# First attention's preparation: index queries and scores by token halves, values between the halves, keys, two bias lines and first queries last

## The edit

Index queries are projected in pieces of 128 tokens instead of 256. For the later half of the tokens: gates, query pieces, and each pair of heads' scores one piece behind. Then the gates of the earlier half, the values' projection, and the earlier half in the same manner. The keys' projection, the bias lines 2 and 3 and the first two query heads come last on TensorE; line 1 stays with line 0 at the start, and line 0 is stored by itself. Bank numbers, semaphores and ScalarE's order follow. The split of the first query weights goes behind the first half's relus on ScalarE, and the lower parts behind each half's choice on VectorE. The load of the first query weights is issued earlier.

```diff
@@ -1660,20 +1661,23 @@
                 for i in range(2):
                     sp.dma_start(raw[:, 1 + i, :], wa[i]).then_inc(wa_in[1 + i], 16)
                 sp.dma_start(causal[:, :], t["causal"]).then_inc(c_in, 16)
+                load_q(sp, 0, 0)
                 sp.dma_start(raw[:, 3, :], wa[2]).then_inc(wa_in[3], 16)
                 sp.dma_start(ident[:, :], t["ident"]).then_inc(c_in, 16)
-                load_q(sp, 0, 0)
                 load_q(sp, 1, 1)
                 for i, name in enumerate(("ln_g", "ln_b")):
                     sp.dma_start(ln_cols[:, i, :], t[name][0, 1].rearrange("(p k) -> p k", k=KC)).then_inc(h_in, 16)
                 sp.dma_start(h[:, :, :], t["x"][0].rearrange("(a p) d -> p a d", p=P)).then_inc(h_in, 16)
-                sp.wait_ge(line_ev, 4)
-                sp.dma_start(lines_d.rearrange("g h m -> h g m"), lines[:, :, :]).then_inc(line_dram, 16)
+                sp.wait_ge(line_ev, 1)
+                sp.dma_start(lines_d[0], lines[:, 0, :]).then_inc(line_dram, 16)
                 sp.wait_ge(line_dram, 16)
                 for j in range(2):
                     sp.dma_start(bias_in_a[:, j, :, SEQ:LINE], bias_tile(0, 1, j, P)[:, 0]).then_inc(bias_in[j], 16)
                     sp.dma_start(bias_in_a[:, j, :, 0:SEQ], bias_tile(0, 1, j, SEQ)[:, 0]).then_inc(bias_in[j], 16)
                 sp.wait_ge(h_in, 48)
+                sp.wait_ge(line_ev, 4)
+                sp.dma_start(lines_d[1:].rearrange("g h m -> h g m"), lines[:, 1:, :]).then_inc(line_dram, 16)
+                sp.wait_ge(line_dram, 32)
                 sp.wait_ge(c_in, 32)
 
             @block.gpsimd
@@ -1682,81 +1686,124 @@
 
             @block.tensor
             def _(pe):
+                def line(g, bank):
+                    pe.matmul(psum[0:REL_HEADS, bank, 0:LINE], rel_tab[:, :], hot[:, g, :], start=True, stop=True).then_inc(line_mm, 1)
+
+                def head_gates(a):
+                    for k in range(KC):
+                        last = pe.matmul(psum[:, 6, a * IDX_HEADS:(a + 1) * IDX_HEADS], xT[:, k, a * P:a * P + P],
+                                         wk[:, k, P:P + IDX_HEADS], start=(k == 0), stop=(k == KC - 1))
+                    last.then_inc(wi_mm, 1)
+
+                def queries(a, c):
+                    if a == TC - 1 and c % 2 == 0:
+                        pe.wait_ge(wa_in[1 + c // 2], 16)
+                    if a == TC - 1 and c == 3:
+                        pe.wait_ge(line_ev, 2)
+                    wv = raw[:, 1 + c // 2, :].rearrange("p (k c) -> p k c", k=KC)
+                    for k in range(KC):
+                        last = pe.matmul(psum[:, 2 + c, a * P:a * P + P], wv[:, k, (c % 2) * P:(c % 2) * P + P], xT[:, k, a * P:a * P + P],
+                                         start=(k == 0), stop=(k == KC - 1))
+                    last.then_inc(qi_mm, 1)
+
+                def scores(a, c):
+                    pe.wait_ge(ki_ev, 1)
+                    pe.wait_ge(qi_ev, 4 * (TC - 1 - a) + c + 1)
+                    for hd in (2 * c, 2 * c + 1):
+                        n = IDX_HEADS * (TC - 1 - a) + hd
+                        wait(pe, s_relu, n - 1)
+                        r0 = IDX_HD * (hd % 2)
+                        pe.matmul(psum[:, n % 2, 0:P * (a + 1)], qiT[r0:r0 + IDX_HD, c, a * P:a * P + P],
+                                  kiT[r0:r0 + IDX_HD, 0:P * (a + 1)], start=True, stop=True).then_inc(s_mm, 1)
+
                 pe.wait_ge(rel_in, 32)
                 pe.wait_ge(neg_done, 1)
-                for g in range(1 + len(B_GROUPS)):
-                    pe.matmul(psum[0:REL_HEADS, 2 + g, 0:LINE], rel_tab[:, :], hot[:, g, :], start=True, stop=True)\
-                      .then_inc(line_mm, 1)
+                line(0, 7)
+                line(1, 5)
                 pe.wait_ge(x_in, 16)
                 pe.wait_ge(wa_in[0], 16)
                 wk = raw[:, 0, 0:KC * 136].rearrange("p (k c) -> p k c", k=KC)
                 for k in range(KC):
                     last = pe.matmul(psum[:, 0, 0:SEQ], wk[:, k, 0:P], xT[:, k, :], start=(k == 0), stop=(k == KC - 1))
-                last.then_inc(pre_mm, 1)
-                for c in range(4):
-                    if c % 2 == 0:
-                        pe.wait_ge(wa_in[1 + c // 2], 16)
-                    wv = raw[:, 1 + c // 2, :].rearrange("p (k c) -> p k c", k=KC)
-                    pe.wait_ge(line_ev, c + 1)
+                last.then_inc(ki_mm, 1)
+                def half_scores(a):
+                    queries(a, 0)
+                    for c in range(1, 4):
+                        queries(a, c)
+                        scores(a, c - 1)
+                    scores(a, 3)
+
+                head_gates(1)
+                half_scores(1)
+                head_gates(0)
+                pe.wait_ge(wa_in[3], 16)
+                wkv = raw[:, 3, :].rearrange("p (k c) -> p k c", k=KC)
+                for aa in range(TC):
                     for k in range(KC):
-                        last = pe.matmul(psum[:, 2 + c, 0:SEQ], wv[:, k, (c % 2) * P:(c % 2) * P + P], xT[:, k, :],
-                                         start=(k == 0), stop=(k == KC - 1))
-                    last.then_inc(pre_mm, 1)
-                for a in range(TC):
-                    for k in range(KC):
-                        last = pe.matmul(psum[:, 1, a * IDX_HEADS:(a + 1) * IDX_HEADS], xT[:, k, a * P:a * P + P],
-                                         wk[:, k, P:P + IDX_HEADS], start=(k == 0), stop=(k == KC - 1))
-                last.then_inc(pre_mm, 1)
-                pe.wait_ge(pre_ev, 6)
-                for n in range(TC * IDX_HEADS):
-                    a, hd = TC - 1 - n // IDX_HEADS, n % IDX_HEADS
-                    wait(pe, s_relu, n - 1)
-                    r0 = IDX_HD * (hd % 2)
-                    pe.matmul(psum[:, n % 2, 0:P * (a + 1)], qiT[r0:r0 + IDX_HD, hd // 2, a * P:a * P + P],
-                              kiT[r0:r0 + IDX_HD, 0:P * (a + 1)], start=True, stop=True).then_inc(s_mm, 1)
-                    if n == IDX_HEADS - 1:
-                        pe.wait_ge(wa_in[3], 16)
-                        wv = raw[:, 3, :].rearrange("p (k c) -> p k c", k=KC)
-                        for k in range(KC):
-                            last = pe.matmul(psum[:, 6, 0:SEQ], wv[:, k, 0:A_HD], xT[:, k, :], start=(k == 0), stop=(k == KC - 1))
-                        last.then_inc(pre_mm, 1)
-                        for aa in range(TC):
-                            for k in range(KC):
-                                last = pe.matmul(psum[:, 7, aa * A_HD:(aa + 1) * A_HD], xT[:, k, aa * P:aa * P + P],
-                                                 wv[:, k, A_HD:2 * A_HD], start=(k == 0), stop=(k == KC - 1))
-                        last.then_inc(pre_mm, 1)
+                        last = pe.matmul(psum[:, 7, aa * A_HD:(aa + 1) * A_HD], xT[:, k, aa * P:aa * P + P],
+                                         wkv[:, k, A_HD:2 * A_HD], start=(k == 0), stop=(k == KC - 1))
+                last.then_inc(kvq_mm, 1)
+                half_scores(0)
+                pe.wait_ge(wi_ev, 2)
+                for k in range(KC):
+                    last = pe.matmul(psum[:, 6, 0:SEQ], wkv[:, k, 0:A_HD], xT[:, k, :], start=(k == 0), stop=(k == KC - 1))
+                last.then_inc(kvq_mm, 1)
+                pe.wait_ge(qi_ev, 8)
+                line(2, 2)
+                line(3, 3)
                 for i in range(2):
-                    a_project(pe, 0, 0, 0, i, 4).then_inc(pre_mm, 1)
+                    a_project(pe, 0, 0, 0, i, 4).then_inc(kvq_mm, 1)
 
             @block.scalar
             def _(act):
+                def line_out(g, bank):
+                    act.wait_ge(line_mm, g + 1)
+                    act.activation(lines[:, g, :], psum[0:REL_HEADS, bank, 0:LINE], ACT.Copy).then_inc(line_ev, 1)
+
+                def queries_out(a, c):
+                    act.wait_ge(qi_mm, 4 * (TC - 1 - a) + c + 1)
+                    act.activation(qiT[:, c, a * P:a * P + P], psum[:, 2 + c, a * P:a * P + P], ACT.Copy).then_inc(qi_ev, 1)
+
+                def relu(a, c):
+                    for hd in (2 * c, 2 * c + 1):
+                        n = IDX_HEADS * (TC - 1 - a) + hd
+                        act.wait_ge(s_mm, n + 1)
+                        wait(act, s_acc, n - 1)
+                        act.activation(rel[:, n % 2, 0:P * (a + 1)], psum[:, n % 2, 0:P * (a + 1)], ACT.Relu,
+                                       scale=IDX_HD ** -0.5).then_inc(s_relu, 1)
+
+                line_out(0, 7)
+                line_out(1, 5)
                 act.wait_ge(x_in, 16)
                 act.activation(xTh[:, :, :], xT[:, :, :], ACT.Copy).then_inc(x_upper, 1)
-                for g in range(1 + len(B_GROUPS)):
-                    act.wait_ge(line_mm, g + 1)
-                    act.activation(lines[:, g, :], psum[0:REL_HEADS, 2 + g, 0:LINE], ACT.Copy).then_inc(line_ev, 1)
-                act.wait_ge(pre_mm, 1)
```

(57 more changed lines are left out.)

## What the kernel has to compute

```python
q, k, v, qi, ki, wi = jnp.split(x @ w_in, list(A_SPLITS), axis=-1)
...
rel = jax.nn.relu(jnp.einsum('bthe,bse->bhts', qi_b, ki) * A_IDX_DIM ** -0.5)
score = jnp.einsum('bth,bhts->bts', wi_b * A_IDX_HEADS ** -0.5, rel)
score = jnp.where(pos[None, :] <= t[:, None], score, -jnp.inf)
_, idx = lax.top_k(score, k_sel)                    # k_sel = 64
k_g, v_g = gather(k, idx), gather(v, idx)
logits = jnp.einsum('bthe,btke->bhtk', q_b, k_g) * A_HEAD_DIM ** -0.5
logits = logits + t5_bias(rel_bias, dist)           # a bias by distance
...
return jnp.einsum('bhtk,btke->bthe', p, v_g)
```

## Baseline

| | |
|---|---|
| median of 3 runs | 1585.97 us (1585.72 to 1587.0) |
| profiled execution | 1587.38 us, span 1585.7 us |
| busy share of the span | TensorE 95%, VectorE 33%, ScalarE 28% |
| weights of the index keys | issued at 2.18 us, landed 5.9 us later |
| first bias line's matmul | begins at 4.49 us |
| last VectorE instruction of the first block | begins at 59.38 us |
| first matmul of the second block | begins at 60.29 us |

### Profiler output for the unedited kernel

How to read it: one execution, slowest core, us unless ns; L and a number is a source line. 1 busy time by engine, 2 the same in 40 slices (tenths; PEclk the granted TensorE clock), 3 DMA queues, 4 the chain that set the end, 5 groups by cost and what they waited for, 6 DMA issues and landing times. The chain is left out here.

```text
span 1585.7 us, 21102 instructions
## 1 busy us (share of the span) xinstructions
PE 1507.2 (95%) x8724; PEld 935.1 (59%) x8724; DVE 517.9 (33%) x873; ACT 449.0 (28%) x881; POOL 16.0 (1%) x21
## 2 busy tenths in 40 slices
PE   8888969999999999997999999999999999999995
PEld 6776845454454554544899999864554544545542
DVE  2655461111121121114645565562121211211214
ACT  3344322112121121115454455431121121211211
POOL 0110000000000000000000000000000000000000
PEclk9998979999999999998999999999999999999998
DMA  6355385999999999995577765376999999999980
GB/s 231 93 197 196 106 356 219 404 416 422 419 418 417 421 420 418 415 403 148 217 209 165 184 183 126 136 314 253 392 421 421 420 416 420 417 417 419 421 367 27
DMA packets 85904, 494.16 MB, mean 312 GB/s; under 512 B 9292, under 2 KB 26252, under 8 KB 31277
## 3 DMA queue, kind: packets, MB, share of 16 engines
q1 hardware_dynamic: 85804, 492.75, 80.3%
HBM read 491.57 MB, written 1.15 MB: 311 GB/s over the span
## 5 line engine op out<-in xcount | busy, mean ns | idle before, releaser
L1499 PE MATMUL psum<-ring,m_X 128*64 128x512 f32 x2048 | 452.2, 594 | 0.0
L1499 PEld LDWEIGHTS psum<-ring,m_X 128*64 128x64 f32 x2048 | 141.7, 137 | 255.8 <-issue 255.8
L1519 PE MATMUL psum<-ring,m_s_s_hid 128*64 128x512 f32 x1024 | 230.7, 592 | 1.0 <-issue 1.0
L1389 DVE SCALAR_TENSOR_TENSOR m_s_s_act<-m_s_s_sig,m_s_slot_gate,psum 128x256 f32<-128x256 f32 x64 | 30.8, 481 | 465.0 <-ACT m_s_s_sig L1312 465.0
L1519 PEld LDWEIGHTS psum<-ring,m_s_s_hid 128*64 128x64 f32 x1024 | 73.8, 137 | 146.1 <-issue 146.1
L1399 DVE TENSOR_TENSOR m_s_y_lo<-psum,m_s_y_hi 128x512 fp32r<-128x512 f32 x128 | 88.6, 692 | 159.8 <-ACT m_s_y_hi L1331 159.8
L1312 ACT ACTIVATE m_s_s_sig<-psum 128x256 f32<-128x256 f32 x64 | 24.5, 383 | 393.6 <-PE psum L1499 393.6
L1331 ACT ACTIVATE m_s_y_hi<-psum 128x512 fp32r<-128x512 f32 x128 | 76.5, 597 | 156.9 <-PE psum L1519 156.9
L1470 PE MATMUL psum<-m_s_pick,xh 128*128 128x256 f32 x512 | 103.9, 284 | 6.9 <-DVE m_s_pick L1379 6.9
L1527 PE MATMUL psum<-m_s_y_hi,m_s_pickT 128*128 128x512 f32 x256 | 108.3, 423 | 1.7 <-DVE m_s_y_lo L1399 1.7
L1470 PE MATMUL psum<-m_s_pick,xl 128*128 128x256 f32 x512 | 103.6, 284 | 0.0
(11 more groups left out here) (248 smaller groups left out, 1695.9 us busy)
## 6 DMA issues: line engine op xcount, KB each, us to landing
ring<-in_moe_w_gate SPq DMA_DIRECT2D x128, 1024.0 KB, 12.3
ring<-in_moe_w_up SPq DMA_DIRECT2D x128, 1024.0 KB, 14.3
ring<-in_moe_w_down SPq DMA_DIRECT2D x128, 1024.0 KB, 8.6
raw<-in_b_w_in_parts SPq DMA_DIRECT2D x24, 1536.0 KB, 7.7
raw<-in_a_w_q SPq DMA_DIRECT2D x8, 1024.0 KB, 5.1
a_wo<-in_a_w_o SPq DMA_DIRECT2D x8, 1024.0 KB, 7.5
b_bias<-bias_lines SPq DMA_DIRECT2D x16, 384.0 KB, 9.6
b_wo<-in_b_w_o SPq DMA_DIRECT2D x4, 1024.0 KB, 12.7
```

The lines of the kernel that those rows point to most:

```text
L1389: dve.scalar_tensor_tensor(out=av[:, :], in0=sig[:, :], scalar=gsl[:, p.b:p.b + 1], in1=psum[:, 4 + p.b, D_EXPERT:], op0=ALU.mult, op1=ALU ...
L1499: last = pe.matmul(psum[half(x), 4 + p.b, :].rearrange("p (i f) -> p i f", i=2), X[:, p.qb, k, 2 * p.b + x, :], ring[:, at:at + 2, k * D_E ...
L1519: last = pe.matmul(psum[half(x), 6 + m, :], hid[:, j, half(x)], down_weights(p.slot, x, j, m), start=(j == 0), stop=(j == 1))
```

## Timing with the edit

The edit hardly moved the run time (-0.26%).

| | before | after |
|---|---|---|
| median | 1586.49 us (8 runs, 1583.79 to 1588.64) | 1582.62 us (8 runs, 1580.49 to 1585.54) |
| profiled execution: time, span | 1587.38 us, 1585.7 us | 1585.54 us, 1583.8 us |
| first sum of the first half done (causal mask added) | 40.24 us | 28.46 us |
| second block's first matmul | 60.29 us | 55.88 us |
| first load of the third block | 199.91 us | 197.77 us |

The ratio of the times is 0.9974 (95% interval 0.9964 to 0.9985), so the kernel is faster by 0.26%, about 4.1 us (the two medians differ by 3.9 us). The before of this table has five more runs than the one above, which is why it differs slightly.

The account below looks back on a forecast made before the run. The first block's chain bounds, ending on VectorE and almost together on TensorE; TensorE's 14.5, 33, 1.3 and 5.4 us sum to about 54. The block ends at 54.3 instead of 59.7, 5.4 us less: 1580.6 us, range 1577.8 to 1583.2.

Parts of the forecast that it names:

- What bounds the block: First block: VectorE's second choice and TensorE with ScalarE behind it end almost together, at about 54.3 instead of 59.7 us.
- Times on VectorE: First block: first sum at 29 to 30 us, its choice 38.5, first lower part 41, second lower part 53 to 54.
- the term that was mis-sized: End of TensorE's chain in the first block: first query heads take 5.4 us at full clock.
- the middle part: TensorE in the first block, behind the index projection: gates, queries, scores, values and keys take some 33 us.
- The tax of 128-column pieces: Index query projection: a 128-column matmul takes 0.117 us against 0.218 for 256, costing each half 0.5 us.
- The clock: TensorE, first block: stalls between scores cost clock, 0.56 before 54.8 us; a fuller engine should keep most of it.
- That the gain passes through whole: Rest of the program follows the first block, so that block's 5.4 us should be the kernel's gain.
- The way to be slower: Pause between lines and index projection keeps TensorE slow; late lines' store and wait end the block beyond 61 us: 1588 us.

## Looking back

### Why the prediction was mostly right

Forecast were 1580.6 us and a gain of 5.4 us. Measured were 1582.62 us and about 4.1 us, inside the range of 1577.8 to 1583.2 us. Of the 2.0 us between 1580.6 and 1582.62, 0.5 is the kernel before, whose median was 1586.49 us in this comparison and not 1585.97; the rest is gain that didn't come.

**The main cause of the gain.** The first block ends 4.41 us earlier, because both of its chains got shorter. VectorE's choice of keys (chains of 8.5 and 6.2 us) can begin earlier, as TensorE projects only the first half's queries ahead of it and fits that half's scores between the pieces: the first sum moved from 40.24 to 28.46 us. TensorE's own chain ends earlier mostly because it spends 3.4 us of the block at half clock instead of 10.2, which is worth about 3.4 us by the estimate below. Projecting the queries for all tokens ahead of the first choice again, with all else changed, made the kernel 0.19% slower than before. Standing the scores behind all query pieces of a half again left no gain that could be measured (0.9999, 0.9982 to 1.0016). Putting the two bias lines or the keys' projection back to their earlier places changed nothing (0.9973 both). So halves and interleaving are both needed, and the other moves are worth nothing that was measured.

**What bounds the block.** The prediction let VectorE and TensorE (with ScalarE's copy behind it) end the block almost together. That held: 59.61 and 59.47 us before (the prediction took 59.7), 54.51 and 55.43 after. It is also why both parts are needed. With the queries projected for all tokens at once TensorE waited 6.21 us for VectorE. With the scores behind the query pieces, VectorE got the second half's first score at 47.09 instead of 39.52 us.

**Times on VectorE.** The first sum was forecast at 29 to 30 us and measured at 28.46; the first lower part (of the split query weights) was to be done at 41 and was at 39.6; the second half's scores at 44 to 45, measured 45.6; the last lower part at 53 to 54, measured 54.5. All within about 1.5 us. That scores between the query pieces hide about 1.5 us of waits for relus was sized well: with the scores behind the pieces the first sum came 1.7 us later. The index keys began at 9.22 us and not at 8.1, as their weights landed later, and still ended at 14.29 (14.5 forecast).

**Times on TensorE, and the term that was mis-sized.** The sum was 14.5 us (index keys done), 33 (gates to keys), 1.3 (two bias lines) and 5.4 (first query heads), about 54 us. Measured, the middle part ended at 47.69 us (47.5 forecast), the lines took 1.39 us, but the heads 5.94 us instead of 5.4, and ScalarE's last copy of 0.4 us stands in no term. So the block ended at 55.4 instead of 54.3 us, which is the 1 us missing from the block. The middle part came out right by two errors that cancel: the values ran at half clock (5.28 us instead of 3.66), and the rest of it was faster than assumed. The tax of 128-column pieces was sized well: 3.74 us for 32 matmuls, 0.117 us each.

**The clock.** The prediction said that a fuller TensorE would keep most of it. That held in size: 3.4 us at half clock instead of 10.2, and at half clock half of the time is lost, so about 3.4 of the 4.4 us on TensorE are clock (an estimate from these stretches). The reason given, that stalls between scores cost the clock, is not shown. With a matmul of 128 columns put behind every score of the old kernel the record shows no pause, and the clock was still at half from 33.6 to 50.7 us and the kernel 0.73% slower; but each score with its filler took about 0.7 us longer than their columns explain, so that run doesn't refute the reason either. What the runs show is narrower, with one trace for each variant. With the first half's scores in a row the clock fell for 6.8 us (old kernel), 10 us (changed kernel with its scores behind the pieces) and 17 us (old kernel with fillers). With a query piece of 16 matmuls between pairs of scores it fell there for 3.4 us or not at all. The second half's scores in a row were followed by 3.4 us at half clock in the old kernel and by none in the other two. The Trainium skill, page "TensorE: Matmul & The Clock Gate", section "What's actually happening", says that the clock has two levels and that how busy TensorE has been sets which is granted. The two levels agree with all windows here (0.50 and 1.00, with values between only where a window spans a change). The run with fillers shows that busy time as the record counts it doesn't suffice to hold the upper one. At the start of the program the record reads 1.00 while matmuls take 0.38 instead of 0.22 us, so there the level can't be read from it.

**That the gain passes through whole.** The prediction took the gain of the first block to be the gain of the kernel, as the rest follows it. This step was only partly right. In the two profiled executions 4.41 us at the second block's start are 2.14 us at the third's (197.77 against 199.91) and 1.9 at the end. The second block's work is unchanged, but in the changed kernel its second query projection runs at half clock 7.5 to 11 us behind the start (1.5 us lost). A second trace of the old kernel had full clock there too, so it is hardly a chance of the first one. When the keys were put ahead of the second half, a slow stretch lay in the pause between the blocks and at the start of the second, and only 0.5 us were handed back (that block took 140.12 us, against 139.62 in the old and 141.89 in the changed kernel). The medians differ by 3.9 us, more than the two traces. The profiled execution of the changed kernel was the slowest of its eight, so others may hand back less, but no trace of such an execution was taken, and this stays open. The Trainium skill, in the same page and section, says that the moment of the change varies from run to run, since the gate's timing runs freely beside the kernel. By that rule the place of a slow stretch would move between executions. The traces don't show it: the two of the old kernel have their slow stretches at the same places within about 0.5 us. The spread of the times (5.1 us over the changed kernel's runs, 4.9 us over the old one's) may come from it, but no run here tells.

**The way to be slower.** The prediction named a pause of TensorE ahead of the index keys and the late store of the bias lines as what could make the kernel slower. The pause between lines and index keys (7.1 to 9.2 us) did not keep TensorE slow (the index keys took 5.07 us instead of 5.87), and the lines' late store, issued at 49.76 us, was waited for only 1.6 us, well ahead of the block's end.

### What to carry to other kernels

When a chain on one engine can't start until another has projected everything, project only what the first half needs, and use the short dependent matmuls as filling between the pieces: here neither of the two gave anything measurable without the other. Look at the granted clock of every stretch when work is reordered, also of the next block, whose work is unchanged: a move that ended a block 1.7 us later cost nothing, and one that ended it 1.5 us earlier gave nothing. A filler matmul has to be tried, as it may cost more than the pause that it fills.

### What was not expected of the hardware

- With a filler put behind every score of the old kernel, TensorE has no pause in the record, and score matmuls of 64 rows and 256 columns and fillers of 128 rows and 128 columns in turn had a granted clock of 0.50 for 13 us, and for 4 more in the keys' projection behind them. A score and its filler took 1.87 us there, about 0.7 us more than records of these columns take in a row.
- The same values' projection, behind the same gates, ran at half clock for most of its 5.28 us in the changed kernel and at full clock (3.66 us) in another that differs only in the place of two bias lines and is 1.0 us later at that point.
- A slow stretch seems to cost by its place: the kernel with fillers has one at 71.4 to 74.7 us, 1 to 5 us behind its second block's start, and took 139.09 us from that start to the third block's first load, the least of all. Its next query weights were asked for 10.68 us behind the block's first request, where the kernel before needs 10.64 and the changed one 12.16. That TensorE has time to spare so early in the block, where it goes on to wait for the softmax, is a reading of the timeline and was not tested.
